# RWKV key norms from split squares: two rounded products per norm, and a later load of the up matrices

## The diff under test

The ones are copied into a rounded tile once in each of the two layers. ScalarE squares the keys twice, once into 32 bits and once into a rounded tile; VectorE subtracts the second from the first, in place; and a norm is two rounded products into one bank. The rounded squares lie where the up matrices were loaded, so the first load of these goes behind the last norm. The norm of the seventh key block moves from the transition to the first receptance slab, on TensorE and on VectorE.

```diff
@@ -82,6 +82,7 @@
         g.eps = sb("eps", [P, 2])
         g.flag = sb("flag", [P, 4])
         g.head_ones = sb("head_ones", [P, P])
+        g.head_ones_r = ctx.enter_context(nc.sbuf_tensor("head_ones_r", [P, P], F32R))
         g.ada = sb("ada", [P, 4, 24, 2])
         g.silu = sb("silu", [P, 2 * NB])
         g.chan = sb("chan", [P, io["chan"].shape[1]])
@@ -415,6 +416,7 @@
     kk = [g.x[:, 5, :], g.extra[:, 0:T]]
     up_flat, up_flat_r = [a[:, 6:8, :].rearrange("p b t -> p (b t)") for a in (g.x, g.x_r)]
     up_raw, up_low, up_high = up_flat[:, D:2 * D], up_flat_r[:, D:2 * D], up_flat_r[:, 0:D]
+    sq_high, sq_low = up_flat_r[:, 0:T], g.x_r[:, 4, :]
     lora_low = [g.x_r[:, 2 + i, :] for i in range(2)]
     lora_high = [g.extra_r[:, 0:T], g.x_r[:, 2, :]]
     rate_sb = [g.x[:, 4 + i, :] for i in range(2)]
@@ -466,6 +468,7 @@
             "piece_mm", "zero_ok", "rows_mm", "rows_sb", "cols_mm", "cols_sb", "vec_ok")
         piece_in = [sem(f"piece_in{i}") for i in range(2)]
         up_high_ok, up_ok, lora_high_ok, lora_ok = sem("up_high_ok", "up_ok", "lora_high_ok", "lora_ok")
+        ones_ok, sq_high_ok, sq_low_ok = sem("ones_ok", "sq_high_ok", "sq_low_ok")
         slab_in, stored, rate_st, kk_st, silu_st, bonus_st, kr_in, v_in = [
             [sem(f"{n}{i}") for i in range(2)]
             for n in ("slab_in", "stored", "rate_stored", "kk_stored", "silu_stored", "bonus_stored", "kr_in", "v_in")]
@@ -541,9 +544,10 @@
             def load_up(w):
                 if w:
                     sp.wait_ge(rate_mm, 2 * CH * NB)
+                else:
+                    sp.wait_ge(norm_mm, CH * NB)
                 sp.dma_start(up_raw.rearrange("p (m n) -> p m n", n=P), g.io["lora_up"][j][:, w * NB:(w + 1) * NB]).then_inc(up_in, 16)
 
-            load_up(0)
             for n in range(1, W_RWKV):
                 if 2 < n <= GATE:
                     slab(n + 1)
@@ -553,6 +557,8 @@
                     store_kk(n - KEY - 2)
                 elif RCP < n <= RCP + 2:
                     store_kk(n - RCP + NB - 3)
+                if n == RCP + 2:
+                    load_up(0)
                 if n == VAL + 5:
                     load_up(1)
                 if n == GATE:
@@ -667,11 +673,15 @@
 
             def norm(b, c):
                 if c == 0:
-                    pe.wait_ge(sq_ok, b + 1)
-                    if b == 0 and ada_in:
-                        pe.wait_ge(cols_sb, len(ada_in))
+                    pe.wait_ge(sq_low_ok, b + 1)
+                    if b == 0:
+                        pe.wait_ge(ones_ok, 1)
+                        if ada_in:
+                            pe.wait_ge(cols_sb, len(ada_in))
                 bank_free(("norm", b, c))
-                pe.matmul(g.ps[:, bank(("norm", b, c)), 0:CW], g.head_ones[:, :], sq[:, chunk(c)], start=True, stop=True).then_inc(norm_mm, 1)
+                out = g.ps[:, bank(("norm", b, c)), 0:CW]
+                pe.matmul(out, g.head_ones_r[:, :], sq_high[:, chunk(c)], start=True, stop=False)
+                pe.matmul(out, g.head_ones_r[:, :], sq_low[:, chunk(c)], start=False, stop=True).then_inc(norm_mm, 1)
 
             def rates(u, c):
                 w, b = divmod(u, NB)
@@ -701,11 +711,9 @@
             for n in range(KEY + 1, W_RWKV):
                 m = 2 + (n - KEY) // NB
                 between = {}
-                if n < RCP - 1 or n == RCP + 1:
-                    q = min(n - KEY - 1, NB - 1)
+                if n < RCP - 1 or n in (RCP, RCP + 1):
+                    q = n - KEY - 1 if n < RCP else n - RCP + NB - 2
                     between = {4: (lambda q=q: norm(q, 0), lambda q=q: norm(q, 1)), 6: (lambda q=q: norm(q, 2),)}
-                elif n == RCP - 1:
-                    between = {2: (lambda: norm(NB - 2, 0), lambda: norm(NB - 2, 1)), 6: (lambda: norm(NB - 2, 2),)}
                 elif n in rates_in:
                     at = (3, 5, 7) if n == GATE else (1, 3, 5)
                     between = {j_: (lambda u=rates_in[n], c=c: rates(u, c),) for c, j_ in enumerate(at)}
@@ -740,6 +748,7 @@
                 if b:
                     act.wait_ge(norm_mm, CH * b)
                 A.activation(sq, evac[b % 2], ACT.Square, scale=ch(g, "k_k", 8 * j + b)).then_inc(sq_ok, 1)
+                A.activation(sq_high, evac[b % 2], ACT.Square, scale=ch(g, "k_k", 8 * j + b)).then_inc(sq_high_ok, 1)
 
             def inverse_root(b):
                 act.wait_ge(max_ok, CH * (b + 1))
@@ -972,6 +981,12 @@
                 dve.wait_ge(lora_high_ok, w + 1)
                 V.tensor_tensor(lora_low[w], lora[w], lora_high[w], op=ALU.subtract).then_inc(lora_ok, 1)
 
+            def low_squares(b):
+                dve.wait_ge(sq_ok, b + 1)
+                dve.wait_ge(sq_high_ok, b + 1)
+                V.tensor_tensor(sq_low, sq, sq_high, op=ALU.subtract).then_inc(sq_low_ok, 1)
+
+            V.tensor_copy(g.head_ones_r[:, :], g.head_ones[:, :]).then_inc(ones_ok, 1)
             V.tensor_scalar(half_mu, ch(g, "mu", 48 * j, 48), 0.5, None, ALU.mult).then_inc(mu_ok, 1)
             V.tensor_scalar(rest_mu, ch(g, "mu", 48 * j, 48), -1.0, 1.0, ALU.mult, ALU.add).then_inc(mu_ok, 1)
             dve.wait_ge(mu_ok, 2)
@@ -1015,18 +1030,7 @@
                 m = 2 + (n - KEY) // NB
                 b = (n - KEY) % NB
                 if b == NB - 1 and m < 5:
-                    if m == 2:
-
-                        def keys_between(k):
-                            if k == 2:
-                                maxima(NB - 2, 0)
-                                maxima(NB - 2, 1)
-                            elif k == 5:
-                                maxima(NB - 2, 2)
-                        transition(m + 1, keys_between)
-                        unit_keys(NB - 2)
-                    else:
-                        transition(m + 1, lambda k: None)
+                    transition(m + 1, lambda k: None)
                     continue
                 if m == 5:
                     if b:
@@ -1051,8 +1055,9 @@
                 if n == VAL + NB - 2:
                     dve.wait_ge(rate_mm, 2 * CH * NB)
                     rate_sums(0)
-                if KEY < n < RCP or n == RCP + 1:
-                    q = min(n - KEY - 1, NB - 1)
+                if KEY < n < RCP or n in (RCP, RCP + 1):
+                    q = n - KEY - 1 if n < RCP else n - RCP + NB - 2
+                    low_squares(q)
                     for c in range(CH):
                         maxima(q, c)
                     unit_keys(q)
```

## The program it belongs to

```python
D_MODEL, SEQ, DEC_SEQ, RWKV_HEADS, RWKV_HEAD = 1024, 128, 1024, 16, 64
def rwkv_mixer(h, p, j, s0):
    ...
    rkvg = jnp.einsum('bsmd,mde->bsme', xs[:, :, :4], p['rwkv_w_in'][j])
    r, k, v, g = rkvg[:, :, 0], rkvg[:, :, 1], rkvg[:, :, 2], rkvg[:, :, 3]
    ...
    kk = heads(k * p['rwkv_k_k'][j])
    kk = kk / jnp.maximum(jnp.sqrt(jnp.sum(kk * kk, axis=-1, keepdims=True)), 1e-12)
    ...
```

## The kernel as it stood

| what | before |
| --- | --- |
| time, median of 3 runs (lowest to highest) | 4685.58 us (4680.41 to 4693.78) |
| profiled execution: its time, its span | 4690.08 us, 4688.3 us |
| mean granted TensorE clock | 0.968 |
| TensorE busy | 4258.9 us (91%) |
| VectorE busy | 2696.7 us (58%) |
| ScalarE busy | 1887.8 us (40%) |
| ScalarE square of the keys (L742), 128x1152 | x16, median 1262 ns |
| VectorE subtraction of input rows (L908), 128x1152, first layer | x26, mean 1356 ns |
| VectorE lower bound of a norm (L914), 128x384, first layer | x24, mean 558 ns |
| TensorE products of the norms (L674) | x96 for 48 norms |

### One profiled run, no edit

How to read it: one execution, slowest core, us unless ns; L and a number is a source line. 1 busy time by engine, 2 the same in 40 slices (tenths; PEclk the granted TensorE clock), 3 DMA queues, 4 the chain that set the end, 5 groups by cost and what they waited for, 6 DMA issues and landing times. The chain is left out here.

```text
span 4688.3 us, 137401 instructions
## 1 busy us (share of the span) xinstructions
PE 4258.9 (91%) x61184; PEld 3665.6 (78%) x61184; DVE 2696.7 (58%) x4665; ACT 1887.8 (40%) x3496; POOL 4.6 (0%) x10
## 2 busy tenths in 40 slices
PE   6999979999997899999998999889999789999978
PEld 2888768888885799766668899877988678888858
DVE  5433547777775654355556433466425577777755
ACT  5333225545554432355554000154332245555542
POOL 0000000000000000000000000000000000000000
PEclk8999989999999999899999999999999899999989
DMA  7444773333325132100000221112446733333341
GB/s 294 150 123 123 223 225 87 98 83 97 87 80 192 63 84 56 51 1 2 1 10 28 95 95 68 57 52 82 117 139 195 236 110 89 98 85 96 85 183 63
DMA packets 542442, 480.77 MB, mean 103 GB/s; under 512 B 29344, under 2 KB 500640, under 8 KB 534176
## 3 DMA queue, kind: packets, MB, share of 16 engines
q1 hardware_dynamic: 411040, 405.91, 27.3%
q10 hardware_dynamic: 130816, 66.07, 5.2%
HBM read 337.94 MB, written 128.71 MB: 100 GB/s over the span
## 5 line engine op out<-in xcount | busy, mean ns | idle before, releaser
L647 PE MATMUL ps<-big_r,stage_r 128*128 128x384 f32 x2976 | 641.3, 350 | 19.1 <-DVE big_r L908 17.7
L647 PEld LDWEIGHTS ps<-big_r,stage_r 128*128 128x128 f32 x2976 | 522.6, 190 | 75.7 <-issue 27.0
L2508 PE MATMUL ps<-big_r,w_out 128*128 128x384 f32 x2304 | 417.8, 341 | 36.5 <-DVE w_out L2624 36.2
L2508 PEld LDWEIGHTS ps<-big_r,w_out 128*128 128x128 f32 x2304 | 407.7, 191 | 44.9 <-DVE w_out L2624 39.2
L647 PE MATMUL ps<-big_r,w_slab_r 128*128 128x384 f32 x1488 | 341.4, 337 | 0.0
L370 PE MATMUL ps<-big_r,stage_r 128*128 128x384 f32 x1536 | 311.7, 337 | 13.2 <-DVE big_r L357 13.2
L2230 DVE TENSOR_REDUCE extra<-ps 128x1 f32<-128x1152 f32 (+1 forms) x144 | 177.6, 1234 | 205.0 <-PE ps L2135 205.0
L370 PEld LDWEIGHTS ps<-big_r,stage_r 128*128 128x128 f32 x1536 | 270.7, 189 | 27.7 <-issue 26.7
L1491 ACT COPY arena<-ps 128x512 f32<-128x512 f32 x288 | 168.9, 587 | 253.4 <-PE ps L1294 252.9
L647 PEld LDWEIGHTS ps<-big_r,w_slab_r 128*128 128x128 f32 x1488 | 268.2, 189 | 0.0
L1645 DVE COPY_PREDICATED arena<-arena,ps 128x128 f32<-128x128 uint32 x720 | 192.9, 325 | 116.6 <-PE ps L1282 115.5
(11 more groups left out here) (259 smaller groups left out, 8087.5 us busy)
## 6 DMA issues: line engine op xcount, KB each, us to landing
w_slab<-in_w SPq DMA_DIRECT2D x138, 512.0 KB, 3.7
scan_in<-x_resid ACTq DMA_DIRECT2D x112, 576.0 KB, 5.9
arena<-scan_in SPq DMA_DIRECT2D x144, 320.0 KB, 3.8
arena<-scan_in SPq DMA_DIRECT2D x288, 128.0 KB, 3.8
arena<-scan_in SPq DMA_DIRECT2D x48, 576.0 KB, 7.5
arena<-scan_in SPq DMA_DIRECT2D x144, 192.0 KB, 4.0
arena<-in_w_ada SPq DMA_DIRECT2D x24, 1024.0 KB, 5.8
x_resid<-in_w_ada SPq DMA_DIRECT2D x24, 1024.0 KB, 4.9
```

What stands on the lines that cost most here:

```text
L647: mm = pe.matmul(g.ps[:, 3 * s + c, 0:CW], w[:, k * P:(k + 1) * P], x[:, k, chunk(c)], start=k == i == 0, stop=k == NB - 1 and i == 2)
L2508: mm = pe.matmul(g.ps[:, bank(i, b), 0:wide[i]], w[:, b, k * P:(k + 1) * P], r, start=k == j == 0, stop=k == NB - 1 and j == 2)
```

## On the chip

About level: a run takes 0.36% more time than it did.

The changed kernel takes 4703.05 us (median; 4694.09 to 4715.42), the kernel before 4687.56 us in the same rounds: a ratio of 1.0036, with a 95% interval of 1.0029 to 1.0044. It is slower by about 15.5 us (4703.05 - 4687.56).

What follows compares the result with a forecast made beforehand. TensorE was taken to bound both RWKV projections; its 15 us saving mostly uncollected, keys gaining 1 us a layer against 6.9 of idling and 2.2 of slow clock: +8 a layer, +16 in all, 4702 us, 8 in 10 between 4687 and 4716.

Steps and rivals of the forecast that it cites:

- A norm falls from 0.66 to 0.35 us on TensorE: In both RWKV layers, a 32-bit norm costs TensorE 0.66 us and its two rounded products will cost 0.35.
- In four key slabs a layer the norm waits about 1.2 us: Key slabs: norm waits for squares subtracted behind weights; such slabs 0.25 us longer, not 0.9 shorter; keys gain 1 us a layer.
- TensorE idles about 9 us in the first receptance slab: Behind its fifth row TensorE awaits the seventh norm's squares; next slab starts at about 267.3 instead of 260.4, 6.9 us a layer.
- The clock falls behind the idling: After TensorE's idling in the first receptance slab, a granted clock of about 0.52 for one stretch, about 2.2 us more a layer.
- The sum, +8 us a layer: Both RWKV layers: key gain, later receptance slab and slow clock together, +8 us a layer, +16 in all.
- The strongest way to the other side: Squares reach TensorE in time, no transition stall, 15 us collected, 4670 us; faster by over 0.3% had chance 0.08.
- the saving: Over 48 norms, 24 in each of two layers, TensorE is spared about 15 us.
- the premise that TensorE is the limit wherever the change acts: Both RWKV projections, where the change acts, are bound by TensorE, its weight loads following each other without a gap.

## Looking back

### Why the prediction came out as it did

**The main cause.** The norm of the seventh key slab was moved into the first receptance slab, behind its fifth row, while the squares it needs are subtracted on VectorE behind the whole transition (the input rows of the receptance matrix, made by VectorE and ScalarE) and behind the weights of the next slab. TensorE waits 8.68 us there in each of the two layers. With this norm alone put back into the last key slab, its subtraction ahead of the transition, and the split squares kept, the kernel is level with the one before (ratio 1.0004, 0.9995 to 1.0014, against 1.0036 with the change). The lengths below are those of a stretch of each RWKV layer, from the copy of the first key slab out of PSUM to that of the third receptance slab. Putting the norm back made the two stretches 14.3 us shorter. On the kernel before, whose 32-bit norms need no subtraction, the same move (with the later load of the up matrices) made them 5.7 us longer: one norm waits 2.69 us for a lower bound that VectorE takes behind the transition, and the clock falls. So the larger part of the loss needs the subtraction, and the rest goes with the move itself.

**The second cause** is smaller: in four or five key slabs of a layer the first norm waits 1.13 to 1.26 us for its squares, which VectorE subtracts behind the weights of the next slab. With the subtraction ahead of these weights, and the norm left where the change has it, the two stretches were 9.1 us shorter.

**The forecast** was 4702 us, 16.4 above the time then known; the medians came out at 4703.05 and 4687.56 us, 15.5 apart. By its steps:

- *A norm falls from 0.66 to 0.35 us on TensorE.* Right: 0.35 us by the weight loads. The Trainium skill, FP8 and Floating Point Precision, section TensorE Precision Notes, has true 32-bit products go four times through the array; the traces agree nearly, with 0.66 us for a 32-bit norm, 3.8 times the 0.173 us of a rounded product of 384 columns.
- *In four key slabs a layer the norm waits about 1.2 us, so that they grow by 0.25 us, and the keys as a whole gain about 1 us.* Nearly: the wait is 1.13 us and a slab takes 14.62 us instead of 14.45. But the second RWKV layer has five of these. There the second key slab grew from 15.74 to 16.06 us, as the norm in it waits 1.26 us too; in the first layer the same slab fell from 16.20 to 15.30. So the step that the keys gain about 1 us in each layer held in the first (1.17 us from the copy of the first key slab to that of the seventh) and failed in the second (0.05 us lost). With the subtraction put ahead of the weights on VectorE, the slabs of 14.62 us take 13.54, and the second key slab of the second layer takes 14.85: the gain was there and an order of instructions withheld it.
- *TensorE idles about 9 us in the first receptance slab, and the next slab starts 6.9 us later.* Right: 8.68 us of waiting. Counted from the copy of the seventh key slab, the next slab starts 8.41 us later in the first layer (38.11 us behind it, against 29.70), or 6.8 us without the slow clock of the next point.
- *The clock falls behind the idling, worth 2.2 us a layer.* Right in kind, somewhat too large. The granted clock is at 0.50 when the products return; four norm products and one row then take 3.88 us (257.91 to 261.79) instead of 2.26 (0.70 + 1.56), a loss of 1.6 us, and 1.75 in the second layer. The Trainium skill, TensorE: Matmul & The Clock Gate, section Part 1: The HAM clock gate, calls the throttled state the default, which activity lifts; the trace agrees, with 1.2 GHz (0.50) in the stretch from 255 to 260 us, behind the idling, and 2.4 GHz (1.00) in that from 265 to 270 us.
- *The sum, +8 us a layer.* The stretches grew by 6.6 and 8.0 us. The sum left out that the three norms of the second receptance slab are cheaper too, 0.93 us, of which a wait of 0.29 us takes part back: 0.6 us given back in each layer. In the second layer this and the oversized clock term nearly cancel the gain of the keys that did not come, so that the total lies as close as it does partly by luck.

**The strongest way to the other side,** that the squares arrive in time and the time falls to 4670 us, did not happen in the change. With both orders mended (the seventh norm in the last key slab, the squares subtracted ahead of the weights), which leaves one wait for squares of some 2.5 us a layer, the kernel is 0.22% faster than before (0.9978, 0.9968 to 0.9987), some 10 us. The other 5 us or so of the saving go in the transition, in both layers. There the second receptance slab starts 31.3 us behind the copy of the seventh key slab instead of 29.7, where a cheaper seventh norm should bring it 0.9 us earlier. So the premise that TensorE is the limit wherever the change acts fails in the transition: before the change already, VectorE (the third busy time in the windows below) has no gap from 240 to 255 us, while TensorE waits for the input rows, 1.34 us for one and 1.06 for the next:

```profile
240.00:245.00 5.00, 3.86 (x21) 3.28 (x20) 5.00 (x6) 1.64 (x2) 0.00 (x0) 1.00 0.00 2
245.00:250.00 5.00, 5.00 (x31) 5.00 (x30) 5.00 (x5) 2.13 (x3) 0.00 (x0) 1.00 0.33 105
250.00:255.00 5.00, 3.98 (x23) 3.66 (x22) 5.00 (x5) 2.04 (x2) 0.00 (x0) 1.00 0.00 0
```

```profile
256.67 0.99 PEld L647 LDWEIGHTS ps<-big_r,stage_r 128*128 128x128 f32 x6 [1.06 <-DVE big_r L908]
```

With the norm in the last key slab the new subtraction, 1.35 us, is one more piece of work for VectorE ahead of this transition, and cheaper products gained nothing there.

### What to carry to other kernels

When TensorE gets cheaper inputs from work on another engine, read where that work stands in the other engine's order, not how busy the engine is: VectorE was 58% busy here, and 1.35 us of new work, late in its order, kept TensorE waiting for up to 8.7 us. Operands that were ready long before are better prepared ahead of a block of work that the consumer does not need; here moving the consumer later instead put its wait into the next stage. A wait of TensorE can cost more than its length, here 1.6 to 1.75 us of slow clock behind 8.68 us of waiting, so read the rows that follow it too. Ask also, stage by stage, which engine is waited for: what TensorE saves in a stage that goes at VectorE's pace is not collected.

### What the runs showed of the hardware that was not expected

The same short wait brought the clock down in one place and not in another. With the seventh norm alone put back into the last key slab, its first weight load waits 2.45 us for the squares in each of the two layers:

```profile
233.38 0.19 PEld L683 LDWEIGHTS ps<-x_resid_r,head_ones_r 128*128 128x128 f32 x1 [2.45 <-DVE x_resid_r L989]
```

```profile
3303.75 0.20 PEld L683 LDWEIGHTS ps<-x_resid_r,head_ones_r 128*128 128x128 f32 x1 [2.45 <-DVE x_resid_r L989]
```

The windows behind the two waits (stretch, length, busy us of PE, PEld, DVE, ACT and POOL, granted clock, DMA share, GB/s):

```profile
235.00:240.00 5.00, 5.00 (x31) 5.00 (x30) 5.00 (x5) 2.58 (x3) 0.00 (x0) 1.00 0.01 3
```

```profile
3305.00:3310.00 5.00, 5.00 (x24) 5.00 (x24) 5.00 (x4) 2.31 (x2) 0.00 (x0) 0.77 0.02 3
```

In the first layer the clock stays at 1.00, and the two norms and the row behind them take 2.19 us (233.38 to 235.57); in the second it falls, and they take 3.76 us (3303.75 to 3307.51). With the squares subtracted ahead of the weights as well, it is the other way round: behind waits of 2.46 and 2.45 us at the same place the clock is 0.66 in the first layer and 1.00 in the second. What decides it is open. The slow rows cost nothing here: from the copy of the seventh key slab to that of the third receptance slab the two layers with the norm put back take 57.69 and 57.68 us, as the transition waits for VectorE.

Behind the wait in the first receptance slab the rows follow without a further wait of TensorE for another engine, so there the slow clock counts. With the move alone, on 32-bit norms, TensorE's weight loads paused four times at rows of the transition (3.1 us in all) and then 2.69 us; the norm and the row behind took 3.70 us instead of 2.22, and the windows of that trace show it:

```profile
255.00:260.00 5.00, 2.63 (x12) 2.01 (x11) 3.13 (x4) 1.65 (x2) 0.00 (x0) 0.88 0.40 120
260.00:265.00 5.00, 5.00 (x23) 4.70 (x23) 1.40 (x2) 3.48 (x3) 0.00 (x0) 0.78 0.19 52
```

The kernel before pauses in the same transition too (1.46, 1.34, 1.06 and 0.67 us), and its clock stays at 1.00 there.
